# Expert gates: one bf16 comparison of both key halves, and a GpSimd copy of the second half

**Profiler page.** How to read it: one execution, slowest core, us unless ns; L and a number is a source line. 1 busy time by engine, 2 the same in 40 slices (tenths; PEclk the granted TensorE clock), 3 DMA queues, 4 the chain that set the end, 5 groups by cost and what they waited for, 6 DMA issues and landing times.

```text
span 3429.5 us, 60901 instructions
## 1 busy us (share of the span) xinstructions
PE 3234.0 (94%) x19488; PEld 2841.2 (83%) x19488; DVE 2349.0 (68%) x4879; ACT 1879.9 (55%) x3468; POOL 323.1 (9%) x390
## 2 busy tenths in 40 slices
PE   7899999999989999999999879999799999879999
PEld 6779987998978898899888768888679888768887
DVE  3666655665889645675888896665646888896665
ACT  4554445434624545555666785555545666775454
POOL 0200020000000000001333200000001333200000
PEclk9999999999999999999999999999899999999999
DMA  5245552555546452545555406565335555306554
GB/s 204 80 148 179 188 176 99 191 186 178 168 136 199 149 184 79 176 137 181 190 188 189 140 0 205 192 194 186 120 111 184 189 188 189 119 18 204 194 192 151
DMA packets 149254, 547.12 MB, mean 160 GB/s; under 512 B 16650, under 2 KB 16698, under 8 KB 148608
## 3 DMA queue, kind: packets, MB, share of 16 engines
q1 hardware_dynamic: 143136, 521.21, 45.8%
q0 software_dynamic: 5984, 24.08, 2.0%
HBM read 542.01 MB, written 3.20 MB: 159 GB/s over the span
## 4 chain that ended last, share of the span: by engine, by line
PE 60%; issue 20%; DVE 11%; POOL 4%; ACT 4%; POOLq 0%; DVEq 0%; DMA 0%; ACTq 0%
PE bank L549 17%; PE bank L551 17%; PE bank L550 17%; POOL parts L3915 4%; DVE ring_low L481 2%; DVE second_hot L4181 2%; PE bank L1261 2%; DVE first_hot L4176 1%; PE bank L2218 1%; PE bank L631 1%; DVE H L4188 1%; PE bank L1409 1%; ACT ring_high L475 1%; DVE acc L2290 1%; PE bank L2419 1%
## 5 line engine op out<-in xcount | busy, mean ns | idle before, releaser
L481 DVE TENSOR_TENSOR ring_low<-ring,ring_high 128x1024 fp32r<-128x1024 f32 x943 | 1144.8, 1223 | 468.5 <-ACT ring_high L475 464.6
L475 ACT ACTIVATE ring_high<-ring 128x1024 fp32r<-128x1024 f32 x943 | 981.2, 1050 | 114.0 <-PE bank L551 92.8
L3950 PE MATMUL bank<-h_feat,ring_high 128*128 128x512 f32 x2048 | 710.2, 394 | 0.0
L549 PE MATMUL bank<-h_feat,ring_high 128*128 128x256 f32 x1984 | 573.7, 289 | 17.3 <-DVE ring_low L481 11.9
L3951 PE MATMUL bank<-h_feat,ring_low 128*128 128x256 f32 x2048 | 567.5, 277 | 0.0
L550 PE MATMUL bank<-h_feat,ring_low 128*128 128x256 f32 x1984 | 566.6, 286 | 0.0
L551 PE MATMUL bank<-h_feat,ring_high 128*128 128x256 f32 x1984 | 566.4, 285 | 0.0
L549 PE MATMUL bank<-ring_low,hid_high 128*128 128x512 f32 x1280 | 500.0, 391 | 6.0 <-DVE hid_low L4212 4.4
L551 PE MATMUL bank<-ring_high,hid_high 128*128 128x512 f32 x1280 | 500.0, 391 | 0.0
L550 PE MATMUL bank<-ring_high,hid_low 128*128 128x512 f32 x1280 | 499.7, 390 | 0.0
L3950 PEld LDWEIGHTS bank<-h_feat,ring_high 128*128 128x128 f32 x2048 | 384.0, 188 | 89.2
(11 more groups left out here) (554 smaller groups left out, 4215.4 us busy)
## 6 DMA issues: line engine op xcount, KB each, us to landing
ring<-stream SPq DMA_DIRECT2D x994, 512.0 KB, 3.3
row<-rows POOLq DMA_DIRECT2D x15, 512.0 KB, 5.2
bias_c<-bias_by_distance POOLq DMA_DIRECT2D x1, 3072.0 KB, 20.2
x_kept<-x_tok POOLq DMA_DIRECT2D x2, 1024.0 KB, 6.0
x_tok<-x_kept POOLq DMA_DIRECT2D x2, 1024.0 KB, 5.8
bias_a<-bias_by_distance POOLq DMA_DIRECT2D x1, 1536.0 KB, 12.0
x_tok<-x POOLq DMA_DIRECT2D x1, 1024.0 KB, 5.5
mem<-mem POOLq DMA_DIRECT2D x1, 1024.0 KB, 9.5
```

The lines of the kernel that those rows point to most:

```text
L475: A.activation(self.high[:, g % HIGH, :], self.ring[:, g % RING, :], ACT.Copy).then_inc(self.rounded, 1)
L481: V.tensor_tensor(self.low[:, g % RING, :], self.ring[:, g % RING, :], self.high[:, g % HIGH, :].bitcast(F32), ALU.subtract).then_inc(self ...
L549: T.matmul(out, lh, rl, start=start, stop=False, **kw)
L3950: T.matmul(out[:, :], wh[:, at], c.ht_both[:, :, n, :], start=n == 0, stop=False, skip_group_check=True)
```

**Timings so far.**

- time before, median of 3 runs: 3441.67 us (3438.83 to 3443.55)
- the profiled execution, its time: 3431.65 us
- its span: 3429.5 us
- busy: PE, DVE, ACT, POOL: 94%, 68%, 55%, 9%
- the gate parts of the two layers: about 1953 to 2052 us and 2968 to 3072 us
- in the 75 us from 1975 us: DVE, ACT, PE, POOL busy: 75.00, 64.27, 56.31, 0.00 us
- DVE instructions in these 75 us, three to a group: 147
- granted TensorE clock in these 75 us: 1.00

**Task.**

```python
def peer_ffn(x, norm_ffn, w_query, sub_keys, expert_down, expert_up):
    ...
    s1, i1 = lax.top_k(s[..., 0, :], 16)
    s2, i2 = lax.top_k(s[..., 1, :], 16)
    cand = s1[..., :, None] + s2[..., None, :]
    top_s, top_c = lax.top_k(cand.reshape(..., 256), 16)
    idx = i1[top_c // 16] * 128 + i2[top_c % 16]
    g = softmax(top_s)
    u = expert_down[idx]
    act = gelu(einsum('btd,bthkd->bthk', xi, u))
    return einsum('bthk,bthkd->btd', g * act, expert_up[idx])
```

**Patch.** VectorE makes one comparison a group instead of two. It compares the first keys and the second keys of four tokens with the numbers 0 to 127, all in bf16, into one buffer with two halves (1,024 elements a partition instead of 512 and 512). ScalarE scales the first half as before. GpSimd, which had nothing to do in this part, copies the second half to fp32 and turns it from [number, token] to [token, number], the order in which TensorE reads it. ScalarE's separate copy of the first keys to bf16 is gone, since the transposed keys are written in bf16 at once. VectorE's loop no longer compares one group ahead for the first half. The buffers move; their number of sets stays four.

```diff
-        self.sel = [c.room("selT", [P, S]) for _ in range(3)]
+        self.both = c.room("keys_of_both", [P, 2, S], BF16)
+        self.sel = c.room("selT", [P, S])
...
-        self.key1 = c.room("first_key", [P, S], BF16)
...
-        self.hot1 = [c.room("first_hot", [P, P, G], BF16) for _ in range(self.SETS)]
+        self.hot = [c.room("hot", [P, 2, P, G], BF16) for _ in range(2)]
...
+        self.hot += [c.room("hot", [P, 2, P, G], BF16) for _ in range(self.SETS - 2)]
...
+        for b in range(self.groups):
+            self.pool_second(G, b)
         c.load(G, self.x_back, c.x[:, :, :], c.x_dram, self.low.at(15))
+
+    def pool_second(self, G, b):
+
+        G.wait_ge(*self.hot_made.at(b))
+        if b >= self.SETS:
+            G.wait_ge(*self.product.at(b - self.SETS))
+        G.tensor_copy(self.hot2[b % self.SETS][:, :, :], view(self.hot[b % self.SETS], P * self.GROUP,
+                                                              [[1, self.GROUP], [self.GROUP, P]])).then_inc(self.hot2_made.sem, 1)
...
         for j, ps in self.t_keys.each(A):
-            A.activation(self.sel[j][:, :], ps, ACT.Copy).then_inc(self.t_keys.out.sem, 1)
-        A.wait_ge(*self.t_keys.out.end())
-        A.activation(self.key1[:, :], self.sel[0][:, :], ACT.Copy).then_inc(self.key1_made.sem, 1)
+            A.activation(self.sel[:, :] if j == 2 else self.both[:, j, :], ps, ACT.Copy).then_inc(self.t_keys.out.sem, 1)
...
-                ins = A.activation(self.gated[b % self.SETS][:, k, :], self.hot1[b % self.SETS][:, :, k], ACT.Copy,
-                                   scale=self.sel[2][:, part(i, BANKS * self.GROUP, b * self.GROUP + k, 1)])
+                ins = A.activation(self.gated[b % self.SETS][:, k, :], self.hot[b % self.SETS][:, 0, :, k], ACT.Copy,
+                                   scale=self.sel[:, part(i, BANKS * self.GROUP, b * self.GROUP + k, 1)])
...
-        def first(b, i=None):
+        def hot(b, i=None):
+
             if i is not None or b >= self.SETS:
                 V.wait_ge(*nth(self.product, b - self.SETS, i, BANKS))
-            V.tensor_tensor(self.hot1[b % self.SETS][:, :, :], self.number[:, :, :],
-                            view(self.key1[:, tokens(b, i)], 0, [[0, P], [1, self.GROUP]]),
-                            ALU.is_equal).then_inc(self.hot1_made.sem, 1)
-
-        def second(b, i=None):
-            V.tensor_tensor(self.hot2[b % self.SETS][:, :, :], view(c.iota, 0, [[0, self.GROUP], [1, P]]),
-                            view(self.sel[1][:, tokens(b, i)], 0, [[1, self.GROUP], [0, P]]),
-                            ALU.is_equal).then_inc(self.hot2_made.sem, 1)
+            V.tensor_tensor(self.hot[b % self.SETS][:, :, :, :], view(self.number, 0, [[0, 2], [self.GROUP, P], [1, self.GROUP]]),
+                            view(self.both[:, 0, tokens(b, i)], 0, [[S, 2], [0, P], [1, self.GROUP]]),
+                            ALU.is_equal).then_inc(self.hot_made.sem, 1)
...
-        with V.Fori(1, self.groups // BANKS - 1) as i:
+        with V.Fori(1, self.groups // BANKS) as i:
             for b in range(BANKS):
-                first(b + 1, i)
-                second(b, i)
+                hot(b, i)
                 times(b - self.LAG, i)
```

More of the change, by code:

```diff
@@ L3849, in __init__ @@
         small = c.top
-        self.numbered = c.span("keys_ready", 1)
+        self.numbered = c.span("keys_numbered", 1)
         self.p_q = Proj(c, 16, c.ht, self.norm.low.at)
@@ L3871, in __init__ @@
         self.gate, self.gate_sum = c.room("gate", [P, 16, R]), c.room("gate_sum", [P, 16])
-        self.sel = [c.room("selT", [P, S]) for _ in range(3)]
+        self.both = c.room("keys_of_both", [P, 2, S], BF16)
+        self.sel = c.room("selT", [P, S])
         self.shifted, self.exp, self.gates = c.span("gate_shifted", 1), c.span("small_exp", 1), c.span("gate_made", 1)
         self.t_keys = Turn(c, 3, lambda j, t: self.keys[:, j, t * P:(t + 1) * P], "act")
-        self.key1 = c.room("first_key", [P, S], BF16)
+        sets = c.top
+        c.top = c.lasting + 4 * P * S
         self.number = c.room("number", [P, P, G], BF16)
-        self.key1_made = c.span("keys_ready", 1)
         c.top = keys_at
-        self.hot1 = [c.room("first_hot", [P, P, G], BF16) for _ in range(self.SETS)]
+        self.hot = [c.room("hot", [P, 2, P, G], BF16) for _ in range(2)]
         assert c.top <= small + 4 * 16 * R
+        c.top = sets
+        self.hot += [c.room("hot", [P, 2, P, G], BF16) for _ in range(self.SETS - 2)]
         c.top = c.ht_at
@@ L3885, in __init__ @@
         self.groups = S // G
-        self.hot1_made, self.hot2_made = c.span("first_hot", self.groups), c.span("second_hot", self.groups)
+        self.hot_made, self.hot2_made = c.span("hot_made", self.groups), c.span("second_hot", self.groups)
         self.hot_gated, self.product = c.span("hot_gated", self.groups), c.span("gate_product", self.groups)
@@ L4043, in act @@
         for j, ps in self.t_keys.each(A):
-            A.activation(self.sel[j][:, :], ps, ACT.Copy).then_inc(self.t_keys.out.sem, 1)
-        A.wait_ge(*self.t_keys.out.end())
-        A.activation(self.key1[:, :], self.sel[0][:, :], ACT.Copy).then_inc(self.key1_made.sem, 1)
+            A.activation(self.sel[:, :] if j == 2 else self.both[:, j, :], ps, ACT.Copy).then_inc(self.t_keys.out.sem, 1)
         def gate(b, i=None):
-            A.wait_ge(*nth(self.hot1_made, b, i, BANKS))
+            A.wait_ge(*nth(self.hot_made, b, i, BANKS))
             if i is not None or b >= self.SETS:
@@ L4166, in dve @@
         V.tensor_tensor(best, g[:, :, :], view(self.gate_sum, 0, [[1, 16], [0, R]]), ALU.mult).then_inc(self.gates.sem, 1)
-        V.wait_ge(*self.key1_made.end())
         V.wait_ge(*self.numbered.end())
+        V.wait_ge(*self.t_keys.end())
         def tokens(b, i):
             return part(i, BANKS * self.GROUP, b * self.GROUP, self.GROUP)
-        def first(b, i=None):
+        def hot(b, i=None):
             if i is not None or b >= self.SETS:
                 V.wait_ge(*nth(self.product, b - self.SETS, i, BANKS))
-            V.tensor_tensor(self.hot1[b % self.SETS][:, :, :], self.number[:, :, :],
-                            view(self.key1[:, tokens(b, i)], 0, [[0, P], [1, self.GROUP]]),
-                            ALU.is_equal).then_inc(self.hot1_made.sem, 1)
-        def second(b, i=None):
-            V.tensor_tensor(self.hot2[b % self.SETS][:, :, :], view(c.iota, 0, [[0, self.GROUP], [1, P]]),
-                            view(self.sel[1][:, tokens(b, i)], 0, [[1, self.GROUP], [0, P]]),
-                            ALU.is_equal).then_inc(self.hot2_made.sem, 1)
+            V.tensor_tensor(self.hot[b % self.SETS][:, :, :, :], view(self.number, 0, [[0, 2], [self.GROUP, P], [1, self.GROUP]]),
+                            view(self.both[:, 0, tokens(b, i)], 0, [[S, 2], [0, P], [1, self.GROUP]]),
+                            ALU.is_equal).then_inc(self.hot_made.sem, 1)
         def times(b, i=None):
@@ L4189, in times @@
                             ALU.mult).then_inc(self.times.sem, 1)
-        first(0)
         for b in range(BANKS):
-            first(b + 1)
-            second(b)
+            hot(b)
             if b >= self.LAG:
                 times(b - self.LAG)
-        with V.Fori(1, self.groups // BANKS - 1) as i:
+        with V.Fori(1, self.groups // BANKS) as i:
             for b in range(BANKS):
-                first(b + 1, i)
-                second(b, i)
+                hot(b, i)
                 times(b - self.LAG, i)
[L4202 to L4207, removed]
+        for b in range(self.groups - self.LAG, self.groups):
+            times(b)
         def split_hidden(k, i=None):
```

**Predicted.** VectorE's comparison and GpSimd's copy, excluding each other, were to bound each group: 0.80 us plus a 0.85 us copy, less 0.05 us, is 1.60 us, 128 x 0.07 = 9 us slower. Predicted 3450 us, range 3420 to 3484.

**After the run.** The edit saved 0.91% of the run time.

The changed kernel takes 3405.41 us (median of 4 runs, 3397.79 to 3410.78), the kernel before 3440.25 us in the same session. The ratio is 0.9909, 95% interval 0.9891 to 0.9926: 34.8 us faster, between 25 and 37 us by the interval.

The account below looks back on a forecast made before the run.

Parts of the forecast that it names:

- the duration of GpSimd's copy of the second keys: GpSimd's 512-element one-input copy, C, had no row: estimated between 0.74 and 1.1 us, taken as 0.85 us.
- the sum: A group's comparison to its end, hand-over and copy: 0.80 us + C, less perhaps 0.05 us; period 1.60 us.
- the comparison's own length: VectorE's wide comparison to its end, before the hand-over to GpSimd: 0.60 + 0.13 us a group.
- What bounds the part: Where the change acts, VectorE sets the pace: a group of four tokens every 1.53 us before the change.
- The price of the wide comparison: VectorE's bf16 comparison of 1,024 elements takes about 0.60 us if it keeps the narrow one's rate.
- VectorE's comparison and GpSimd's copy exclude each other: When VectorE reads two SBUF inputs, as the new comparison does, it and GpSimd's copy cannot overlap.
- How long the copy keeps VectorE out: The whole copy, C, counts in each group's loop, less perhaps 0.05 us of GpSimd's start.
- ScalarE as the next bound at 1.32 us: ScalarE's four copies a group would bound next at about 1.32 us, so at most 27 us saved over 128 groups.
- The way to the other side: Copy takes 0.63 us or excludes VectorE only partly: period 1.38 us, 19 us less, 3423 us; faster had chance 0.38.

**Why the prediction was wrong.**

The forecast was 3450 us, 8 to 9 us slower, with a range of 3420 to 3484 us. The kernel took 3405.41 us, 34.8 us less than before, and left the range at the fast end. The step that failed is the duration of GpSimd's copy of the second keys. The forecast had a group of four tokens at 1.60 us and the trace has 1.27 us. Of the difference, 0.20 us are the copy's duration (0.65 us instead of 0.85 us), 0.07 us that it keeps VectorE out for less than the sum had, and 0.06 us the comparison's own length. Over 128 groups that is 42 us, nearly all of the 45 us between forecast and measurement.

**The main cause.** Each group of four tokens takes VectorE 1.27 us instead of 1.53 us. The fp32 comparison of the second keys (0.60 us) is gone, the doubled bf16 comparison takes 0.60 us where the single one took 0.33 us, and 0.07 us come back as a wait for GpSimd: 1.53 - 0.60 + 0.27 + 0.07 = 1.27 us. Over 128 groups that is 33 us. The traces show 1.26 us a group over 60 us and 30.8 us less in the two gate parts.

**What bounds the part: right.** The forecast had VectorE set the pace of the gate parts, with 1.53 us a group before. VectorE was busy for 60.00 of 60 us before and after. The price of the wide comparison, 0.60 us, was right too: without GpSimd's copies the comparisons and multiplications followed each other every 0.60 us.

**VectorE's comparison and GpSimd's copy exclude each other: right.** The forecast read this from an addition of GpSimd that took 1.44 us instead of 0.74 us under a subtraction of VectorE. With a copy of 1,024 elements instead of 512, the comparison, itself unchanged, took 1.22 us instead of 0.75 us, and the period grew from 1.26 to 1.75 us. With no copy it fell to 1.20 us. The Trainium skill ("SBUF — State Buffer", Who interferes with whom) says that a VectorE instruction with two SBUF inputs contends with a GpSimd instruction that reads SBUF, and that the one that issues second waits for the whole of the first. The traces agree on the exclusion and not quite on its length: VectorE's work began 0.12 us before the copy's recorded end.

**The copy's duration: the step that failed.** No row gave it. It was put at 0.85 us, from two-input additions of GpSimd at 2.2 ns an element, with a range of 0.74 to 1.1 us that began at half of that slope. It measured 0.65 us for 512 elements and 1.13 us for 1,024: 0.94 ns an element and 0.18 us fixed. The fixed part was right, and the slope is 0.43 of the two-input one. The sign of the forecast hung on this one number, since its loop came to 0.75 us plus the copy against 1.53 us of before: every copy under 0.78 us meant faster.

**How long the copy keeps VectorE out: the rest of the error.** With 0.65 us the forecast's own sum still gives 1.40 us a group, 17 us faster. Measured were 1.27 us. In the trace the next comparison starts 0.46 us after the copy's start, when the multiplication lets VectorE go, and loses only 0.07 us: its work begins 0.53 us after the copy's start, while the copy ends 0.12 us later. With the copy of 1,024 elements it began 0.12 us before the copy's end as well. The sum had 0.60 us in this place, the whole copy less 0.05 us. And the comparison ends 0.74 us after its start, of which 0.07 us is this wait, so 0.67 us of its own instead of the 0.73 us that the sum had. With the hand-over of 0.07 us from the comparison's end to the copy's start, the loop is then 0.67 + 0.07 + 0.53 = 1.27 us.

**ScalarE as the next bound at 1.32 us: wrong.** It also capped the gain at 27 us. 1.32 us is the time from the first start to the last end of four copies. Back to back they came every 0.300 us (200 in 60 us), 1.20 us a group, when GpSimd did not copy. In the changed kernel ScalarE is busy for 59.92 of 60 us, and still with half of its copies left out the period stayed at 1.27 us. Why its copies spread to fill 1.26 us without recorded gaps stays open.

**The way to the other side was named, with too little weight and too small a size.** The forecast gave 3423 us for a copy of 0.63 us or one that shuts VectorE out for part of its time, and 0.38 to a faster kernel. Both held nearly at once (a copy of 0.65 us that keeps VectorE out for 0.53 us), and the kernel gained 34.8 us instead of that case's 19 us.

**What to carry to other kernels.**

When one duration decides the sign of a forecast and no row has it, work out the break-even first and give the range its full width: one- and two-input forms of GpSimd differed here by more than a factor of two an element. An instruction of VectorE that waits for GpSimd shows as busy and long, not as idle (1.22 us instead of 0.68 us here), so compare its duration with that of the same shape elsewhere. Look for work of VectorE beside which the GpSimd copy is free: here that was the multiplication, which reads one input from SBUF and one from PSUM and took 0.60 us with and without the copy. Other kinds of VectorE work were not tried.

**What the runs showed of the hardware.**

The opening of the changed kernel's gate part has four comparisons back to back, with the copies between them. The timeline, at 1965 us and behind it, shows the last of them:

```profile
1965.21 1.13 DVE L4188 TENSOR_TENSOR hot<-number,keys_of_both 128x1024 bf16<-128x1024 bf16 x1
1965.73 1.11 POOL L3921 CAST second_hot<-hot 128x512 f32<-128x512 bf16 x1
...
1966.79 0.66 POOL L3921 CAST second_hot<-hot 128x512 f32<-128x512 bf16 x1
```

Comparison and copy take 1.13 and 1.11 us where they overlap, and 0.68 and 0.65 us alone. Counted back from their ends, the comparison did its work from 1965.66 and the copy from 1966.19, 0.53 us later. The copy before them ran from 1964.68 for 1.10 us, so its work began at 1965.13, 0.53 us before the comparison's. They take turns of 0.53 us each, and comparisons start every 1.06 us (1964.15 and 1965.21). So about 0.53 us of a copy's 0.65 us keep the comparison out, as in the middle of the part, and the comparison keeps the copy out for about 0.53 us too. The last 0.12 us of a copy and the start of the next comparison lie beside each other. The split that was expected before the experiments, 0.60 us of comparison and 0.46 us of copy, gives the same 1.06 us but does not fit these ends. GpSimd's recorded durations are rough, so the last few hundredths are not certain.

A bf16 comparison of 1,024 elements costs 0.60 us from start to start when GpSimd does not copy, even with a repeated outer dimension and runs of only four elements, and one of 512 costs 0.33 us. GpSimd's copy from bf16 at every fourth element to fp32 costs 0.94 ns an element. The Trainium skill ("GPSIMD Engine Reference", Performance versus the Vector engine) has 769 ns for 512 elements in a tight loop of 1.8 cycles an element, and 1.03 cycles an element where the ports limit a short loop body. At its 1.2 GHz the second is an estimated 0.86 ns an element, and the copy's 0.94 ns lies near it; which loop body the copy runs, no run here shows.
